# Layer 1's SwiGLU products: four-pass fp32 matmuls on 176 columns replaced by split single-pass matmuls on 352 and 176 columns

## The edit

The gate, up and down jobs of layer 1 are no longer plain. H2 (the normed input of gate and up) and I1 (their product) become fp32r tiles with the hi and the lo half side by side; TensorE multiplies the hi weights by both halves in one matmul of 352 columns, and adds the lo weights by the hi half, 176 columns, into the first 176. So a bank holds two half results. ScalarE copies the second half to LT, VectorE adds the first half to it, then scales. ScalarE makes the hi weights and VectorE alone the lo weights of these 68 jobs; for the up jobs VectorE does that inside the job's own work, between the scaling of gate and the product. ScalarE copies the product's hi half, VectorE subtracts its lo half in the next gate job. In the norm ahead of the stage VectorE also writes the lo half of H2. The semaphores' declarations, the lambda form of `high` and the helper `outs2` (the first 352 columns of a bank) are left out here.

```diff
--- before.py
+++ after.py
@@ -156,8 +156,9 @@
         add("out", 1, m, KT, single(4), "a")
     turn[0] = 0
     for f in range(NF):
-        for j in range(2):
-            add(("gate", "up")[j], 1, f, KT, single(4), "d")
+        g, u = single(4), single(4)
+        add("gate", 1, f, KT, g, None)
+        add("up", 1, f, KT, u + g, "d")
     for m in range(KT):
         b = single(4)
         for p, (a, e) in enumerate(PARTS):
@@ -172,10 +173,16 @@
 LAST = (J["in", 0, POOL_IN[-1]], J["out", 0, KT - 1])
 
 
-PLAIN = [o.l == 1 and o.kind in ("q", "out", "gate", "up", "down") for o in JOBS]
-
-
-ON_POOL = [o.kind == "out" or o.l == 1 and o.kind != "k" for o in JOBS]
+PLAIN = [o.l == 1 and o.kind in ("q", "out") for o in JOBS]
+
+
+def split_on_pool(o):
+    if o.l == 0:
+        return o.kind == "out"
+    return o.kind in ("q", "out", "memk", "memv", "v")
+
+
+ON_POOL = [split_on_pool(o) for o in JOBS]
 HI_COUNT, LO_COUNT = [], []
 _n = [0, 0]
 for _p, _plain in zip(ON_POOL, PLAIN):
...
@@ -292,10 +299,11 @@
         NPT = sum(len(t) for t in KEY_TILES)
         PT = [at(f"PT{u}", [P, NPT, QT], F32, o_t + 4 * NPT * QT * u) for u in range(len(UNITS))]
         assert 4 * NPT * QT * len(UNITS) <= 4 * ZP + 2 * ROW + 8 * S
-        G1 = [at(f"G1{i}", [P, NQ], F32, o_t + 4 * NQ * i) for i in range(2)]
+        GU = [at(f"GU{i}", [P, 2, NQ], F32, o_t + 8 * NQ * i) for i in range(2)]
         SQ1 = [at(f"SQ1{i}", [P, NQ], F32, o_t + 4 * NQ * (4 + i)) for i in range(2)]
         SS1 = at("SS1", [P, NQ], F32, o_t + 4 * NQ * 6)
         Y1 = at("Y1", [P, KT, NQ], F32, o_t + 4 * NQ * 8)
+        LT = [at(f"LT{i}", [P, 2, NQ], F32, o_t + 4 * NQ * (16 + 2 * i)) for i in range(2)]
 
 
         o = o_i
@@ -313,12 +321,12 @@
         PM1 = at("PM1", [P, 4, MEM], F32, o)
         PTM1 = at("PTM1", [P, 4, 2, QT], F32, o + 4 * SW)
         assert o + 8 * SW <= o_i + 2 * RING * ROW
-        I1 = at("I1", [P, NF, NQ], F32, o_i)
+        I1 = at("I1", [P, NF, 2, NQ], F32R, o_i)
         QF = at("QF", [P, NMT, NQ], F32, o_y)
         QM1 = at("QM1", [P, 2, NQ], F32, o_y + 4 * NMT * NQ)
         C1 = at("C1", [P, KT, NQ], F32, o_y + 4 * KT * NQ)
         QB = at("QB", [P, NMT, NQ], F32, o_y + 8 * KT * NQ)
-        H2 = at("H2", [P, KT, NQ], F32, o_h)
+        H2 = at("H2", [P, KT, 2, NQ], F32R, o_h)
 
 
         o_m = take(8 * KT * MEM)
...
@@ -547,6 +557,22 @@
                         if i == len(order) - 1:
                             ins.then_inc(mm_done, 1)
 
+            def packed(js, outs, right, order, wait_k=None, first=True, final=True):
+
+                for j in js:
+                    begin(j)
+                for i, k in enumerate(order):
+                    if wait_k:
+                        wait_k(i)
+                    both = right[:, k, :, :].rearrange("p s q -> p (s q)")
+                    for j, o in zip(js, outs):
+                        wh, wl = weights(j)
+                        end = final and i == len(order) - 1
+                        MM(o, wh[:, i, :], both, start=first and i == 0, stop=False)
+                        ins = MM(o[:, 0:NQ], wl[:, i, :], right[:, k, 0, :], start=False, stop=end)
+                        if i == len(order) - 1:
+                            ins.then_inc(mm_done, 1)
+
             def split(h, l, cuts):
                 return lambda k: ([h[:, k, c] for c in cuts], [l[:, k, c] for c in cuts])
 
...
@@ -871,21 +900,21 @@
 
 
             js = [J["gate", 1, 0], J["up", 1, 0]]
-            plain(js, [outs(j) for j in js], H2, range(KT), lambda i: pe.wait_ge(h_hi, 2 * KT + i + 1))
+            packed(js, [outs2(j) for j in js], H2, range(KT), lambda i: pe.wait_ge(h_lo, 2 * KT + i + 1))
             pe.wait_ge(ss2, 3 * (KT - 1))
             norm_cols(mine, SS1)
             for f in range(1, NF):
                 for kind in ("gate", "up"):
                     j = J[kind, 1, f]
-                    plain([j], [outs(j)], H2, range(KT))
+                    packed([j], [outs2(j)], H2, range(KT))
                     if (kind, f) == ("gate", 1):
                         norm_rows(N_X1, ROWS, mine)
             for m in range(KT):
                 for p, (a, e) in enumerate(PARTS):
                     j = J["down", 1, (p, m)]
-                    plain([j], [outs(j)], I1, range(a, e),
-                          (lambda i, a=a: pe.wait_ge(*reader_of(J["up", 1, a + i]))) if m == 0 else None,
-                          first=(p == 0), final=(p == 2))
+                    packed([j], [outs2(j)], I1, range(a, e),
+                           (lambda i, a=a: pe.wait_ge(inner_lo, NF + a + i + 1)) if m == 0 else None,
+                           first=(p == 0), final=(p == 2))
             pe.wait_ge(y_ss, 4 * (KT - 1))
             norm_cols(mine, SS1)
             norm_rows(N_D1, ROWS, mine)
...
@@ -1142,17 +1171,26 @@
                         table(ROOT)
                     if o.i == KT - 1:
                         root(N_Y1, (0, 2))
-                        stream(2, QS, 8 * 6, H2, sq1, ss1)
+                        stream(2, QS, 8 * 6, lambda k: H2[:, k, 0, :], sq1, ss1)
                         root(N_X1, (0, 2))
                         rows_out(N_X1, RSTD[:, 0:NQ], ROWS[:, 0:NQ])
                         table(SILU)
-                if (o.kind, o.l) == ("gate", 1):
-                    act.wait_ge(*reader_of(j))
-                    g = G1[o.i % 2][:, :]
+                if (o.kind, o.l) == ("up", 1):
+                    g = GU[o.i % 2][:, 0, :]
+                    act.wait_ge(mm_done, j + 1)
+                    if o.i >= 2:
+                        act.wait_ge(*reader_of(J["up", 1, o.i - 2]))
+                    copy(LT[o.i % 2][:, :, :], PP[o.banks[0] // 2][:, :, NQ:2 * NQ]).then_inc(lo_kept, 1)
+                    act.wait_ge(gate_scaled, o.i + 1)
                     A(g, g, ACT.Silu).then_inc(silued, 1)
+                    act.wait_ge(inner_ready, o.i + 1)
+                    copy(I1[:, o.i, 0, :], GU[o.i % 2][:, 1, :]).then_inc(inner_hi, 1)
                 if (o.kind, o.l) == ("down", 1) and o.reader:
                     m = o.i[1]
-                    act.wait_ge(*reader_of(j))
+                    act.wait_ge(mm_done, j + 1)
+                    act.wait_ge(*reader_of(J["up", 1, NF - 1] if m < 2 else J["down", 1, (2, m - 2)]))
+                    copy(LT[m % 2][:, 0, :], bank(o.banks[0])[:, NQ:2 * NQ]).then_inc(lo_kept, 1)
+                    act.wait_ge(down_scaled, m + 1)
                     square(m, Y1[:, m, :], sq1, ss1, y_sq, y_ss, 3 * (KT - 1))
                     if m == 0:
                         table(ROOT)
@@ -1279,12 +1317,16 @@
                             dve.wait_ge(yq_normed, k)
                             summed(k - 1, QS, QS).then_inc(xq_new, 1)
                 if r >= FEW_FROM:
-                    for k in range(KT + 1):
+                    for k in range(KT + 3):
                         if k < KT:
                             normed(k, slice(0, w), slice(0, w)).then_inc(y_normed, 1)
-                        if k and k - 1 not in BY_POOL[r]:
+                        if 0 < k <= KT and k - 1 not in BY_POOL[r]:
                             dve.wait_ge(y_normed, KT * r + k)
                             summed(k - 1, slice(0, w), cut).then_inc(x_new[0], 1)
+                        if g_x is not None and k >= 3:
+                            dve.wait_ge(h_hi, KT * r + k - 2)
+                            low(H2[:, k - 3, 1, :], X[:, k - 3, cut], gain(g_x + k - 3), H2[:, k - 3, 0, :]) \
+                                .then_inc(h_lo, 1)
                     return
                 for k in range(KT):
                     for c, _ in pieces:
...
@@ -1406,7 +1448,8 @@
             dve.wait_ge(consts_in, 16)
             main = -1
             for j, o in enumerate(JOBS):
-                weights_lo(j + (LOOK + 1 if j in LAST else LOOK))
+                if (o.kind, o.l) != ("up", 1):
+                    weights_lo(j + (LOOK + 1 if j in LAST else LOOK))
                 if (o.kind, o.l, o.i) == ("in", 0, 6):
                     split_memory(0)
                     invert(N_SRC, (0, 8))
...
@@ -1461,24 +1504,19 @@
                     invert(N_Y0, (0, 5))
                     stream(0, N_Y0, Y, slice(0, NS), 8 * 1, 8 * 2)
                     last_square(0, sq0, ss0, sq2, ss2)
-                if o.kind in ("gate", "up"):
-                    n, f = (NS, o.i) if o.l == 0 else (NQ, NF + o.i)
-                    g = (G1 if o.l else GT)[o.i % 2][:, :]
-                    prd = I1[:, o.i, :] if o.l else PRD[o.i % 2][:, :]
-                    ps = prod0(j) if o.l == 0 else bank(o.banks[0])[:, 0:NQ]
-                    cut = halves if o.l == 0 else (lambda x: x)
+                if o.kind in ("gate", "up") and o.l == 0:
+                    g, prd, ps = GT[o.i % 2][:, :], PRD[o.i % 2][:, :], prod0(j)
                     dve.wait_ge(mm_done, j + 1)
                     if o.kind == "gate":
                         if o.i == 0:
```

(53 more changed lines are left out.)

## What the kernel has to compute

```python
def rms_norm(x, g):
    y = x * lax.rsqrt(jnp.mean(x * x, axis=-1, keepdims=True) + EPS)
    return y * g

for l in range(DEPTH):                      # DEPTH = 2
    ...
    y = jnp.concatenate([y_main, y_mem], axis=-1) @ w_out[l]
    x = x + rms_norm(y, norm_gains[l, 1])
    h = rms_norm(x, norm_gains[l, 2])
    gu = h @ w_gate_up[l]
    y = (jax.nn.silu(gu[..., :D_FF]) * gu[..., D_FF:]) @ w_down[l]
    x = x + rms_norm(y, norm_gains[l, 3])
```

## Baseline

| | |
|---|---|
| time, 3 runs | 1033.53 us median (1033.27 to 1076.64) |
| profiled execution, slowest core (7) | span 1044.2 us, core 7's mean granted clock 0.955 |
| profiled execution, other cores | spans 1013.8 to 1043.6 us |
| core 4 of that execution | span 1014.8 us, clock 0.982 |
| core 3 | span 1032.6 us, clock 0.956 |
| page, busy share: PE, DVE, ACT, POOL | 94%, 42%, 30%, 18% |
| page, L546 (plain matmuls) on H and I | 147.1 us and 60.2 us busy |

### One profiled run, no edit

How to read it: one execution, slowest core, us unless ns; L and a number is a source line. 1 busy time by engine, 2 the same in 40 slices (tenths; PEclk the granted TensorE clock), 3 DMA queues, 4 the chain that set the end, 5 groups by cost and what they waited for, 6 DMA issues and landing times.

```text
span 1044.2 us, 15138 instructions; the slowest of 8 cores (1013.8 to 1044.2 us)
## 1 busy us (share of the span) xinstructions
PE 985.1 (94%) x6560; PEld 937.3 (90%) x6560; DVE 434.2 (42%) x640; ACT 310.7 (30%) x568; POOL 190.4 (18%) x154
## 2 busy tenths in 40 slices
PE   4899988997999999999999999999999989999996
PEld 2687768987999999999999999997787989999996
DVE  6877994247733321333332333477533021111001
ACT  7431235534332222222221123254455430000100
POOL 4333524625000000000000000432552110000001
PEclk9999998998999999999999999998999998888888
DMA  9230013431222222222222222363112255555552
GB/s 292 82 129 16 16 61 119 145 102 48 74 80 79 80 81 81 81 80 81 81 81 82 81 67 76 102 203 91 61 61 71 73 162 185 183 184 180 180 182 84
DMA packets 32278, 109.52 MB, mean 105 GB/s; under 512 B 3707, under 2 KB 5627, under 8 KB 31867
## 3 DMA queue, kind: packets, MB, share of 16 engines
q1 hardware_dynamic: 30915, 106.07, 32.3%
q10 hardware_dynamic: 1296, 2.47, 0.7%
HBM read 107.81 MB, written 0.72 MB: 104 GB/s over the span
## 4 chain that ended last, share of the span: by engine, by line
PE 80%; DVE 12%; issue 2%; POOL 2%; ACT 2%; DMA 1%; SPq 0%; POOLq 0%; DVEq 0%
PE PP L546 20%; PE PP L507 18%; PE PP L511 17%; PE PP L509 17%; DVE XL L1183 2%; PE PP L648 1%; DVE SEL L1229 1%; DVE HL L1183 1%; DVE SEL L1227 1%; DVE PM L1319 1%; PE PP L559 1%; DMA XS<-in_x 1%; DVE ZB L1240 1%; DVE Y L1260 1%; DVE X L1264 1%
## 5 line engine op out<-in xcount | busy, mean ns | idle before, releaser
L507 PE MATMUL PP<-HH,WH 128*128 128x296 f32 (+1 forms) x880 | 201.9, 307 | 10.0 <-DVE HL L1183 10.0
L511 PE MATMUL PP<-HH,WL 128*128 128x296 f32 (+1 forms) x880 | 199.4, 304 | 0.0
L509 PE MATMUL PP<-HL,WH 128*128 128x296 f32 (+1 forms) x880 | 199.2, 303 | 0.0
L1552 POOL TENSOR_TENSOR SS<-SS,SQ 128x592 f32<-128x592 f32 (+1 forms) x42 | 48.5, 1154 | 630.6 <-ACT SQ L931 629.3
L1195 DVE TENSOR_TENSOR WL<-WR,WH 128x1024 fp32r<-128x1024 f32 (+2 forms) x92 | 114.2, 1249 | 107.1 <-ACT WH L900 107.1
L507 PEld LDWEIGHTS PP<-HH,WH 128*128 128x128 f32 x880 | 145.7, 191 | 13.8 <-DVE HL L1183 10.3
L546 PE MATMUL PP<-H,WR 128*128 128x176 f32 x832 | 147.1, 348 | 3.2 <-ACT H L900 3.2
L546 PEld LDWEIGHTS PP<-H,WR 128*128 128x128 f32 x832 | 146.2, 218 | 3.7 <-issue 3.7
L509 PEld LDWEIGHTS PP<-HL,WH 128*128 128x128 f32 x880 | 146.2, 191 | 0.5 <-issue 0.2
L511 PEld LDWEIGHTS PP<-HH,WL 128*128 128x128 f32 x880 | 145.5, 190 | 0.5
L900 ACT ACTIVATE WH<-WR 128x1024 fp32r<-128x1024 f32 (+2 forms) x110 | 110.3, 1005 | 45.0 <-DMA WR<-in_w 44.9
(11 more groups left out here) (181 smaller groups left out, 1219.7 us busy)
## 6 DMA issues: line engine op xcount, KB each, us to landing
WR<-in_w SPq DMA_DIRECT2D x172, 512.0 KB, 3.8
WR<-in_w SPq DMA_DIRECT2D x16, 384.0 KB, 3.2
XS<-in_x SPq DMA_DIRECT2D x8, 512.0 KB, 11.2
X<-in_slots ACTq DMA_DIRECT2D x8, 296.0 KB, 5.5
MR<-in_mem SPq DMA_DIRECT2D x2, 1024.0 KB, 11.6
WR<-in_w SPq DMA_DIRECT2D x6, 192.0 KB, 2.3
MK<-in_masks SPq DMA_DIRECT2D x1, 814.0 KB
out_t<-X SPq DMA_DIRECT2D x8, 88.0 KB, 1.8
```

The costliest lines, as they stand in the source:

```text
L507: MM(o, wh, r, start=first, stop=False)
L509: MM(o, wh, r, start=False, stop=False)
L511: ins = MM(o, wl, r, start=False, stop=last)
L1552: G.tensor_tensor(ss, ss, sq[k % 2], ALU.add).then_inc(added, 1)
```

## Measured

The kernel now needs 1.8% more time.

| | before | changed |
|---|---|---|
| time, median | 1033.4 us (1021.54 to 1076.64) | 1048.67 us (1045.61 to 1105.98) |
| ratio of the times | | 1.0178, 95% interval 1.0094 to 1.0262 |
| profiled execution, slowest core | 1044.2 us | 1046.8 us |
| core 4 of it, clock 1.00 at 870 to 950 us in both | 1014.8 us | 1028.9 us |
| page, busy share: PE, DVE, ACT | 94%, 42%, 30% | 93%, 51%, 38% |

The kernel is slower by some 15 us; whether by more than 2%, the interval leaves open. In some executions two or four cores run the attention stage, ahead of the change, at a granted clock of about 0.8 and reach the changed stage some 16 us late (in the profile before, core 3 ends its out jobs at 858.1 us, core 4 at 841.5), so the time of the slowest core falls on different levels with the same kernel.

A forecast was written before the change was run, and what follows sets the result against it. The prediction took a loop of ScalarE and VectorE to replace TensorE as the bound: gate and up 13 us more, down 6 us and a few back, edges 4 us, in sum about 10 us slower, 1044 us, range 1026 to 1062.

The forecast's parts named there:

- What bounds the stage: Last stage, gate, up and down: bound by TensorE alone before, by a loop of ScalarE and VectorE after the change.
- The length of the loop: Gate and up: about 5.4 us a pair with handovers, against 4.8 before; 13 us more over 21 pairs.
- TensorE's saving: Gate, up and down: 0.243 us a product scaled by columns, from 0.30; 128 us in all, 32 less.
- The way it could have ended faster: Looser loop, hidden splits, TensorE's 32 us saved but for 10 us of edges: 1011 us; faster by over 2% given 0.10.
- The other risk I named: 176-column matmul costing 0.30 us like a plain product: 0.46 a product, 1115 us; slower by over 2% given 0.30.
- Down: Engines' loop about 5.7 us an output tile, TensorE's own 5.3, before 6.6: 6 us back and a few more.
- Edges: A third VectorE pass for each tile in the norm, a copy and an addition for the last tile: 4 us.
- the early tile: First down tile can run while the last gate and up pair is finished: part of a few us more back.
- The sum: Whole kernel: all terms together about 10 us slower, 1044 us; within 2% given 0.60.

## Review

### Why the prediction was right, and which of its terms were off

The forecast was 1044 us, about 10 us slower, within 1026 to 1062. Measured were 1048.67 against 1033.4 us. The stage figures below are those of core 4, whose span grew by 14.1 us. A product is one 128x128 tile of weights on all its columns: in the changed kernel a wide matmul of 352 columns and a narrow one of 176. A pair is the gate and the up job of one tile, 16 products.

**What bounds the stage: right.** I held that the change turns a stage bound by TensorE into one bound by a loop of ScalarE and VectorE, who now have to prepare weights. That loop is the main cause of the outcome. On core 4 a gate and up pair went from 4.75 to 5.04 us, with no matmul on the chain that ended last; TensorE by itself needs 4.36. Moving one call, ScalarE's hi weights of the next gate block, from behind its copy of the product to the gap ahead of it brought the pair to 4.36 us and the kernel from 1048.67 to 1028.96 us. On core 4 it took off 18.0 us, 11.7 of them in gate and up and 5.2 in down. Leaving all 352 narrow matmuls out of gate and up, with the loop as it was (TensorE then busy for 57 of 80 us, at a granted clock of 0.83), left the pair at 5.05 us and core 4's span at 1027.4 us (1028.9).

**The length of the loop: 5.4 us forecast, 5.04 measured.** The durations were right to 0.01 us (1.22 and 0.52 for VectorE's two kinds, 1.05 for ScalarE's), but I added them end to end. In the trace an instruction starts about 0.08 us before the one ahead of it on the same engine ends, as in the changed kernel's lo weights at 901.80 for 1.23 us and the next operation at 902.94. By the loop the 22 pairs lost 6.4 us (5.04 - 4.75 for each) where I had 13; the stage lost 8.5, the rest at its start.

**TensorE's saving: 32 us forecast, about 12.7 possible.** I scaled the narrow matmul by its columns, to 0.081 us, and a product to 0.243. It takes 0.273, and takes it with 88 columns too: the narrow matmul costs 0.11 us with either width. 528 products at 0.297 - 0.273 us are about 12.7 us. The loading of weights would explain it: each matmul of the pair brings its own 128x128 block, and in the changed kernel's trace a narrow matmul's load starts 0.11 us behind the load of the wide one, and the next 0.16 us behind that, which is the wide matmul's time by columns. PEld's timeline, changed kernel, core 4:

```profile
904.10 0.19 PEld L571 LDWEIGHTS PP<-H,WH 128*128 128x128 f32 x1
904.21 0.19 PEld L572 LDWEIGHTS PP<-H,WL 128*128 128x128 f32 x1
904.37 0.19 PEld L571 LDWEIGHTS PP<-H,WH 128*128 128x128 f32 x1
```

The Trainium skill, "TensorE: Matmul & The Clock Gate", section "LDWEIGHTS (loading the stationary operand)", gives the ns of a load as its columns over 1.2; for 128 columns that is an estimate of 107 ns. The trace agrees at granted clock 1.00 (0.11 us), and not at 0.53, where the narrow matmul's load and the one ahead of it start 0.21 us apart (974.14 and 974.35). That the load is the cause is argued, as a fixed price of every matmul would look the same; that the columns from 176 down to 88 aren't is shown.

**The way it could have ended faster: wrong by the same term.** I gave 1011 us if the loop came loose. The loop could indeed be loosened, but TensorE had no 32 us to give. With the loop opened by that one move the kernel took 1028.96 us, ratio 1.0026 (0.9969 to 1.0084) to the kernel before, and core 4's span was 3.9 us below it: 3.3 less in gate and up, 3.2 less in down, 2.3 more in the norm, 0.8 more at the end. The other risk I named, a narrow matmul as dear as a plain product (0.30 us), did not come: 0.11.

**Down: 6 us and more forecast to come back, 2 lost.** I took the engines' loop (5.7 us a tile) for the bound; it is TensorE's, 22 products of 0.273, 6.0 us, and by it down gives back 4 us: 48.95 for 52.7 us, as it took with down split and gate and up plain again. The changed kernel had 54.7, since the first tile ran ahead of the last pair and TensorE stood still for 3.42 us, for the lo half of I1's last tile. PE's timeline, changed kernel, core 4 (in brackets the idle time and what ended it):

```profile
973.68 0.66 PE L571 MATMUL PP<-I,WH 128*128 128x352 f32 x1 [3.42 <-DVE I L1574]
974.14 0.35 PE L572 MATMUL PP<-I,WL 128*128 128x176 f32 x1
974.28 0.56 PE L571 MATMUL PP<-I,WH 128*128 128x352 f32 x1
974.64 0.35 PE L572 MATMUL PP<-I,WL 128*128 128x176 f32 x1
974.79 0.56 PE L571 MATMUL PP<-I,WH 128*128 128x352 f32 x1
```

From there to 979.35 us a product takes 0.51 us, at a granted clock of 0.53 from 973 to 980: 11 products with 0.24 us lost on each, 2.7 us. Wait and half clock together are 6 us. With the loop shortened by that one move the wait was 0.97 us, the granted clock stayed at 1.00 behind it (960 to 972 us), and down took 49.5 us. I had counted the early tile as a gain only, and the clock not at all.

**Edges: 4 us forecast.** The norm grew by 2.2 us and the end by 0.7. Gate and up has 5.0 us beyond its 22 pairs of 5.04 us (115.9 - 110.9), where the kernel before had 2.9 beyond 22 of 4.75, so 2.1 us more were lost at its start, which I had not counted. The granted clock was 0.67 there from 848 to 856 us, and 0.79 at the start of the kernel before (845 to 853 us); how much of the 2.1 us that is was not measured.

**The sum: near in part by luck.** The errors offset each other: gate and up were put 4.5 us too high (13 for 8.5, by a loop 0.36 us too long for each pair), the edges 1.1 us too high, down 8 to 9 us too low (a product 0.03 us too short, a wait and a clock left out).

### What to carry to other kernels

When matmuls are made cheaper at the price of preparation by other engines, write down one period of those engines with every wait between them, and compare it with TensorE's new period, not with the share of time that they are idle: here VectorE was busy for 58 of 80 us and still set the pace, since each block went from ScalarE to VectorE and back. Look in such a loop for the gap of the engine that hands over, and move the hand-over into it; one moved call was worth 19.7 us of 1048.67. Do not price a narrow matmul that brings its own weights by scaling a wide one down: here it cost 0.11 us with 176 columns and with 88. And work that starts ahead of its last input can turn into a wait, here 3.42 us, with TensorE's granted clock at 0.53 behind it.

### What the runs showed of the hardware that was not expected

- A matmul of 352 fp32r columns followed by one of 176 or of 88, each with its own weights, took 0.273 us in both cases at granted clock 1.00.
- At half clock the two took 0.51 us, again with 176 and with 88 columns. In the changed kernel (176 columns) core 4's products were back at 0.273 us by 980 us, 6 us after its wait in down; with the narrow matmul on 88 columns core 4 stayed at 0.50 from 1000 us to the end of down, though PE's row is full. The same kernel's core 3 stood at 0.50 from 900 to 945 us, at 1.00 from 960 to 1010, and at 0.50 again from 1020 to 1060. Why the clock came back in one stretch and not in the others stays open.
- At granted clock 1.00 the load of a narrow matmul's weights started 0.11 us behind the load of the wide one, at 0.53 it started 0.21 us behind.
- In the profile before, cores 6 and 7 ran from 900 to 1000 us at a granted clock of 0.81 while cores 4 and 5 of the same die had 1.00, all with the same work.
- In the kernel with the one moved call, the weight blocks came to core 4 at 237 GB/s (870 to 950 us), with a mean DMA share of 0.78, with no wait of TensorE on them in that stretch and 4.8 us of waits of ScalarE.
